# Router logits from stationary router weights, with w_out read in transposed column order

### Which function is being tuned?

```python
mixed = jnp.concatenate([rms_norm(o_a, out_norm_mla_g[l]),
                         rms_norm(o_b, out_norm_moba_g[l])], axis=-1)
x = x + mixed @ w_out[l]                                   # [256, 1024] @ [1024, 1024]
h2 = rms_norm(x, ffn_norm_g[l]).reshape(B * S, D)
...
g_logits = (h @ w_rg).astype(jnp.float32) + b_rg           # 4 columns
_, g_top = lax.top_k(g_logits, 1)
e_logits = ((h @ w_re).astype(jnp.float32) + b_re).reshape(T, N_GROUPS, EXPERTS_PER_GROUP)   # 32 columns
e_in_group = jnp.take_along_axis(e_logits, g_sel[:, None, None], axis=1)[:, 0]
e_vals, e_top = lax.top_k(e_in_group, EXPERT_TOPK)
...
x = x + hierarchical_moe(h2, ...)
```

### What does the change do?

The columns of `w_out` are taken in the order that `xn` needs, so that each half of the projection yields four whole blocks, and VectorE adds and writes contiguous blocks. The first tile is turned ahead of the last half of the projection. The router weights, with the gain `gf` folded in by GpSimd and padded to 64 columns, become the stationary side, for even and odd blocks in two column groups of 64; the transposed logits are copied out of PSUM, and a matmul with a 0/1 matrix adds the two groups and turns them back. The fourth `start_output` moves ahead of the rank matmuls, in place of `keep_busy(5, 5)`.

```diff
+        w_rT = y_sb[:, 0:KT * 64].rearrange("p (k n) -> p k n", k=KT)
+        pick_r = y_sb[:, KT * 64:KT * 64 + NG + NE]
+        logitT = u_sb[:, 0:S]
...
+            pool.wait_ge(s["pv_done"], 2 * H)
+            pool.wait_ge(s["wr_in"], 32)
+            pool.wait_ge(s["late_gains_in"], 16 * 5)
+            step(pool.memset(w_rT[:, :, :], 0.0))
+            pool.tensor_tensor(w_rT[:, :, 0:NG + NE], w_r[:, :, :], gf[:, :].unsqueeze(2).to_broadcast([P, KT, NG + NE]), ALU.mult)
+            pool.tensor_tensor(pick_r, const[:, CI:CI + NG + NE], const[:, CI + 64:CI + 64 + NG + NE], ALU.add).then_inc(s["wrT_ready"], 1)
...
             def project_out(g, t, banks, halves=(0, 1)):
                 for hf in halves:
                     for k in range(4 * g, 4 * g + 4):
-                        ins = pe_.matmul(B[banks[hf]][:, :], actT[:, k, t * P:(t + 1) * P], w_out[:, k, 512 * hf:512 * hf + 512],
+                        ins = pe_.matmul(B[banks[hf]][:, :].rearrange("p (j n) -> p j n", j=4), actT[:, k, t * P:(t + 1) * P],
+                                         w_out[:, k, :].rearrange("p (n j) -> p j n", j=KT)[:, 4 * hf:4 * hf + 4, :],
                                          start=(k == 4 * g), stop=(k == 4 * g + 3))
...
-            project_out(0, 1, (2, 3))
-
-            for t in range(NT):
-                pe_.wait_ge(s["x1_ready"], 2 * t + 2)
-                for hf in range(2):
-                    for k in range(4):
-                        ins = pe_.transpose(B[((0, 1), (6, 5))[t][hf]][:, k * P:(k + 1) * P], xn[:, t, 4 * hf + k, :], ident)
-                    ins.then_inc(s["hT_done"], 1)
-            pe_.wait_ge(s["wr_in"], 32)
-            for t in range(NT):
-                pe_.wait_ge(s["h2T_ready"], 2 * t + 2)
-                for k in range(KT):
-                    ins = pe_.matmul(B[(7, 4)[t]][:, 0:NG + NE], actT[:, k, t * P:(t + 1) * P], w_r[:, k, :], start=(k == 0), stop=(k == KT - 1))
-                ins.then_inc(s["logit_done"], 1)
+            project_out(0, 1, (2, 3), (0,))
+
+            def h_turn(t, hf):
+
+                pe_.wait_ge(s["x1_ready"], 2 * t + hf + 1)
+                for k in range(4):
+                    ins = pe_.transpose(B[((0, 1), (6, 5))[t][hf]][:, k * P:(k + 1) * P], xn[:, t, 4 * hf + k, :], ident)
+                ins.then_inc(s["hT_done"], 1)
+
+            def logits(t, hf):
+
+                pe_.wait_ge(s["h2T_ready"], 2 * t + hf + 1)
+                for k in range(4 * hf, 4 * hf + 4):
+                    c = 64 * (k % 2)
+                    ins = pe_.matmul(B[7][c:c + 64, t * P:(t + 1) * P], w_rT[:, k, :], actT[:, k, t * P:(t + 1) * P],
+                                     start=(k < 2), stop=(k >= KT - 2), skip_group_check=True)
+                return ins
+
+            h_turn(0, 0)
+            h_turn(0, 1)
+            project_out(0, 1, (2, 3), (1,))
+            pe_.wait_ge(s["wrT_ready"], 1)
+            h_turn(1, 0)
+            logits(0, 0)
+            logits(0, 1)
+            h_turn(1, 1)
+            logits(1, 0)
+            logits(1, 1).then_inc(s["logitT_done"], 1)
+            pe_.wait_ge(s["logitT_ready"], 1)
+            for t in range(NT):
+                pe_.matmul(B[4][:, 64 * t:64 * t + NG + NE], logitT[:, t * P:(t + 1) * P], pick_r, start=True, stop=True).then_inc(s["logit_done"], 1)
...
-            keep_busy(5, 5)
+            start_output(1, 1)
             pe_.wait_ge(s["rank_in"], 1)
...
-            start_output(1, 1)
             keep_busy(5, 4)
...
-                    x = x_sb[:, t, 512 * hf:512 * hf + 512]
+                    x = x_sb[:, t, :].rearrange("p (n j) -> p j n", j=KT)[:, 4 * hf:4 * hf + 4, :]
+                    out_part = B[banks[hf]][:, :].rearrange("p (j n) -> p j n", j=4)
...
-                        dve.scalar_tensor_tensor(out=xn[:, t, :, 64 * hf:64 * hf + 64], in0=permuted(B[banks[hf]][:, :]),
-                                                 scalar=r_o[:, t, 0:1], in1=permuted(x), op0=ALU.mult, op1=ALU.add).then_inc(s["x1_ready"], 1)
+                        dve.scalar_tensor_tensor(out=xn[:, t, 4 * hf:4 * hf + 4, :], in0=out_part,
+                                                 scalar=r_o[:, t, 0:1], in1=x, op0=ALU.mult, op1=ALU.add).then_inc(s["x1_ready"], 1)
...
-            add_group(0, 1, (2, 3), 6)
-            for t in range(NT):
-                for hf in range(2):
-                    turned(2 * t + hf, gf, ((0, 1), (6, 5))[t][hf], "hT_done", t, 4 * hf, "h2T_ready")
+            def h_turned(t, hf):
+
+                dve.wait_ge(s["hT_done"], 2 * t + hf + 1)
+                dve.tensor_copy(actT[:, 4 * hf:4 * hf + 4, t * P:(t + 1) * P],
+                                B[((0, 1), (6, 5))[t][hf]][:, :].rearrange("p (k n) -> p k n", k=4)).then_inc(s["h2T_ready"], 1)
+
+            add_group(0, 1, (2, 3), 6, (0,))
+            h_turned(0, 0)
+            h_turned(0, 1)
+            add_group(0, 1, (2, 3), 6, (1,))
+            h_turned(1, 0)
+            h_turned(1, 1)
+            dve.wait_ge(s["logitT_done"], 1)
+            dve.tensor_copy(logitT, B[7][:, 0:S]).then_inc(s["logitT_ready"], 1)
```

More of the change, by code:

```diff
@@ L219, in layer @@
             down_done y_dve y_act back_ready scat_done weight_ready nb_ready ovk_ready ovt_done ov_ready y_out
-            act_sq hot_half back_half y_stored dve_step act_step pool_step""".split()
+            wrT_ready logitT_done logitT_ready act_sq hot_half back_half y_stored dve_step act_step pool_step""".split()
         s = {n: sem(n) for n in names}
@@ L1050, in turned @@
                                   gain[:, k:k + 4].unsqueeze(2).to_broadcast([P, 4, P]), ALU.mult).then_inc(s[ready], 1)
-            def permuted(x):
-                return x.rearrange("p (n k) -> p k n", k=KT)
             dve.wait_ge(s["gx_in"], 16)
@@ L1170, in add_group @@
                     dve.wait_ge(s["outp_done"], first + hf + 1)
-                    x = x_sb[:, t, 512 * hf:512 * hf + 512]
+                    x = x_sb[:, t, :].rearrange("p (n j) -> p j n", j=KT)[:, 4 * hf:4 * hf + 4, :]
+                    out_part = B[banks[hf]][:, :].rearrange("p (j n) -> p j n", j=4)
                     if g == 1:
-                        dve.scalar_tensor_tensor(out=x, in0=B[banks[hf]][:, :], scalar=r_o[:, t, 1:2], in1=x,
+                        dve.scalar_tensor_tensor(out=x, in0=out_part, scalar=r_o[:, t, 1:2], in1=x,
                                                  op0=ALU.mult, op1=ALU.add).then_inc(s["x1b_ready"], 1)
@@ L1198, in _ @@
             for t in range(NT):
-                dve.wait_ge(s["logit_done"], t + 1)
+                dve.wait_ge(s["logit_done"], NT)
                 for dst, c0, c1 in ((glog[:, t, 0:NG], 0, NG), (elog[:, t, :], NG, NG + NE)):
-                    ins = dve.scalar_tensor_tensor(out=dst, in0=B[(7, 4)[t]][:, c0:c1], scalar=r_f[:, t:t + 1],
+                    ins = dve.scalar_tensor_tensor(out=dst, in0=B[4][:, 64 * t + c0:64 * t + c1], scalar=r_f[:, t:t + 1],
                                                    in1=b_row[:, c0:c1], op0=ALU.mult, op1=ALU.add)
```

### Where does the old version spend its time?

How to read it: one execution, slowest core, us unless ns; L and a number is a source line. 1 busy time by engine, 2 the same in 40 slices (tenths; PEclk the granted TensorE clock), 3 DMA queues, 4 the chain that set the end, 5 groups by cost and what they waited for, 6 DMA issues and landing times.

```text
span 376.3 us, 6183 instructions
## 1 busy us (share of the span) xinstructions
PE 343.6 (91%) x2296; PEld 199.9 (53%) x2296; DVE 142.3 (38%) x411; ACT 109.4 (29%) x291; POOL 34.9 (9%) x79
## 2 busy tenths in 40 slices
PE   6999999999999999999999999896795797799794
PEld 5444445558974456757465465642452264263561
DVE  2000866936753255338435252241251152123113
ACT  4003446455760035042231332211311131122220
POOL 0060855303300000000000000000000000000000
PEclk9899999999999998999999999998999699789999
DMA  8999300009729939379999999999999999999913
GB/s 276 369 416 432 120 0 2 1 16 409 263 80 418 360 106 377 113 283 376 416 375 396 422 418 418 415 419 418 418 415 421 418 418 415 420 418 420 411 66 115
DMA packets 24757, 117.31 MB, mean 312 GB/s; under 512 B 5664, under 2 KB 6048, under 8 KB 16288
## 3 DMA queue, kind: packets, MB, share of 16 engines
q1 hardware_dynamic: 24736, 117.02, 77.8%
HBM read 115.97 MB, written 1.05 MB: 311 GB/s over the span
## 4 chain that ended last, share of the span: by engine, by line
PE 67%; DMA 20%; SPq 4%; ACT 2%; DVE 2%; POOL 2%; issue 2%; DVEq 0%; POOLq 0%; ACTq 0%
DMA ring<-in_w_up 18%; PE bank L939 11%; PE bank L833 7%; PE bank L702 6%; PE bank L970 5%; PE bank L893 5%; PE bank L981 5%; PE bank L949 5%; PE bank L709 4%; PE bank L778 3%; SPq L273 3%; PE bank L683 2%; PE bank L871 2%; DMA ring<-in_w_in 2%; PE bank L731 1%
## 5 line engine op out<-in xcount | busy, mean ns | idle before, releaser
L939 PE MATMUL bank<-ring,x_sb 128*32 128x512 f32 x464 | 62.7, 663 | 18.6 <-DMA ring<-in_w_up 18.6
L1330 DVE COPY zone<-bank 32x256 f32<-32x256 f32 x64 | 26.7, 417 | 79.6 <-PE bank L970 79.1
L652 ACT COPY zone<-bank 128x512 f32<-128x512 f32 x32 | 18.7, 585 | 85.9 <-PE bank L939 84.3
L949 PEld LDWEIGHTS bank<-const,zone 128*128 128x128 f32 x256 | 31.6, 191 | 14.2 <-ACT zone L652 9.8
L939 PEld LDWEIGHTS bank<-ring,x_sb 128*32 128x32 f32 x464 | 13.5, 115 | 41.7 <-DMA ring<-in_w_up 19.6
L949 PE MATMUL bank<-const,zone 128*128 128x32 f32 x256 | 33.0, 273 | 2.1 <-ACT zone L652 2.1
L970 PE MATMUL bank<-ring,zone 128*32 128x256 f32 x480 | 32.8, 391 | 1.7 <-DVE zone L1323 1.7
L643 ACT COPY zone<-bank 32x256 f32<-32x256 f32 x64 | 23.3, 364 | 32.2 <-PE bank L970 31.8
L893 PE MATMUL bank<-zone,actT 128*128 128x128 f32 x256 | 32.3, 280 | 0.0
L893 PEld LDWEIGHTS bank<-zone,actT 128*128 128x128 f32 x256 | 29.8, 192 | 2.9 <-ACT zone L652 2.1
L981 PE MATMUL bank<-zone 128*128 128x512 f32 x64 | 29.5, 604 | 0.0
(11 more groups left out here) (217 smaller groups left out, 376.5 us busy)
## 6 DMA issues: line engine op xcount, KB each, us to landing
ring<-in_w_up SPq DMA_DIRECT2D x30, 1024.0 KB, 19.8
ring<-in_w_down SPq DMA_DIRECT2D x30, 1024.0 KB, 18.3
ring<-in_w_gate SPq DMA_DIRECT2D x29, 1024.0 KB, 17.7
ring<-in_w_in SPq DMA_DIRECT2D x8, 976.0 KB, 13.6
ring<-in_w_out SPq DMA_DIRECT2D x2, 2048.0 KB, 23.1
x_sb<-in_x SPq DMA_DIRECT2D x2, 512.0 KB, 4.1
zone<-in_w_gate SPq DMA_DIRECT2D x1, 1024.0 KB, 4.9
zone<-in_w_up SPq DMA_DIRECT2D x1, 1024.0 KB, 7.1
```

Source lines behind the costliest of these rows:

```text
L652: act.copy(u_sb, B[5][:, :]).then_inc(s["u_ready"], 1)
L939: ins = pe_.matmul(B[5][C * j:C * j + C, :].rearrange("p (g n) -> p g n", g=2), xg[:, k, C * i:C * i + C], weights[:, k, :, :], start=(k < ...
L949: ins = pe_.matmul(B[6][:, C * c:C * c + C], u_sb[:, P * c:P * c + P], const[:, CS:CS + C], start=True, stop=True)
L1330: ins = dve.tensor_copy(y_sb[C * i:C * i + C, 256 * q:256 * q + 256], B[7][C * q:C * q + C, 0:256])
```

### What were the times without the change?

| | |
|---|---|
| median of 3 runs | 379.88 us |
| span of the profiled execution | 376.3 us |
| TensorE matmul busy | 343.6 us (91%) |
| VectorE busy / ScalarE busy | 142.3 us (38%) / 109.4 us (29%) |
| moved by DMA | 117.31 MB, mean 312 GB/s |
| chain that ended last, shares | TensorE 67%, DMA 20% |
| granted clock of TensorE, 146 to 147 us | 0.50 |
| granted clock of TensorE, 151 to 153 us | 1.00 |
| DMA rate, 178 to 236 us | 408 GB/s |

### What happened to the run time?

The kernel now needs 7.6% more time.

The changed kernel takes 407.68 us (median of 4 runs, 405.78 to 409.03) against 379.35 us for the kernel before (4 runs, 377.68 to 379.93): a ratio of 1.0756 with a 95% interval of 1.0709 to 1.0803. It is 28.3 us slower by the medians. The profiled executions lie 406.9 - 376.3 = 30.6 us apart; that of the changed kernel was its longest run, at 409.03 us.

The account below looks back on a forecast made before the run. TensorE was taken to set the pace in the last projection, transfers after the router. 379.9 us before, plus 28.2 for strided passes, minus 1.3 for the shorter chain, gave 406.8, stated as 406; range 391 to 409 us.

Parts of the forecast that it names:

- That the projection is bound by TensorE and that its length goes straight to the end: Last projection, 109.55 to 137.99 us: TensorE runs 64 passes without a gap, 27.54 us; a shift of the router shifts the end.
- That the step of 32 bytes costs what the step of 512 costs: Projection's w_out read: each pass 0.87 us, as in the accumulators' start matmuls, instead of 0.43; 28.2 us more over 64 passes.
- The last step, from 406.8 down to 406 us: End of the sum: projection passes at full clock may come out a little below 0.87 us, so 406 instead of 406.8.
- reads "with gaps": Matmul's moving side: reads with gaps, seen in the start matmuls at 512 bytes, cost twice a contiguous pass.
- That the clock does not matter for a gapped pass: Start matmuls: passes 0.87 us apart at half clock, two taking 1.95 us at full clock, tail included; reads set the cost.
- The rival by which a step of 32 bytes runs at full rate: Projection: 32 bytes read at full rate, 512 slow for its own reason; kernel ends at 378.6 us; chance of faster 0.24.
- the one with half the penalty: Projection: the strided read costs only 14 us more, ending at 392.6 us; no chance of its own given.
- That the chain behind the projection gets shorter by 1.3 us: From the last projection pass through logits and ranks to the gather: 1.3 us of gain in all.
- The last addition was to be faster without its permuted write: VectorE's last addition behind the projection loses its permuted write, part of the shorter chain; no size of its own.
- the 6.2 forecast: Between the last projection pass and the logits: from 6.8 us to about 6.2, first tile turned and half the logits done early.
- where 0.7 was forecast: Between rank matmuls and gather: no start matmul stands there any more, 0.7 us less of waiting for the gather.

### Why was the prediction right, and where its sizes were off?

**The main cause.** The change reads the output projection's float32 weights, the moving side of the matmul, with a step of 32 bytes from column to column. That costs 0.92 us for each of the 64 passes in place of 0.43, 58.8 us in place of 27.5. With this read put into the kernel before, with the additions in its column order and nothing else of the change, it took 410.89 us against 378.32. With the read contiguous again in the changed kernel, the additions as before and the second tile's first turn behind the first tile's logits, it took 377.75 against 378.32 (ratio 0.9982, 0.9952 to 1.0012). What that kernel keeps of the change moves the time by no more than the measurement resolves.

**That the projection is bound by TensorE and that its length goes straight to the end: right.** The passes grew by 31.3 us, the stretch from the projection to the gather grew from 45.17 to 75.15 us, and the two profiled executions lie 30.6 us apart. From the gather to the end it is 221.6 us before and 222.3 after. Nothing was caught up in between, because the slots of the ring, into which the experts' weights stream, come free by the projection's own progress: the queue waited up to 29.3 us for it, 12.8 before, and from 162 to 170 us the transfers of the changed kernel moved 0 GB/s.

**That the step of 32 bytes costs what the step of 512 costs: right, and the size was a little low.** The prediction took the price of a pass, 0.87 us, from the matmuls that start the accumulators, whose moving side is read at a step of 512 bytes. Nothing in its rows showed that 32 bytes would cost the same; it gave a faster kernel, with the step of 32 bytes at full rate, a chance of 0.24. Measured side by side, a pass took 0.858 us at 512 bytes and 0.913 at 32, and in the projection itself 0.919. This is the term that was mis-sized: 28.2 us forecast, 31.3 measured. The last step, from 406.8 down to 406 us because a pass might come out below 0.87, went the wrong way.

The forecast of 406 us lies 1.7 us below the median of 407.68, and part of that closeness is luck. The sum stood on 379.9 us for the kernel before, whose median of four runs is 379.35, and the profiled executions lie 30.6 us apart where the medians lie 28.3 apart.

**Why it doubles.** Extra matmuls in the kernel before, with nine read patterns at full clock, separate the possible reasons. A pass of 512 columns took, contiguous, 0.430 us, every 8 bytes 0.452, every 16 bytes 0.897, every 32 bytes 0.913. Pairs of neighbours every 32 bytes cost 0.458 when both lie in one aligned 16-byte line and 0.898 when a border of such lines runs between them. So neither the gap nor its length decides, but whether two successive reads find the same 16-byte line. The prediction spoke of reads "with gaps", and that is too wide: every 8 bytes is a gap too, and costs 0.02 us a pass. The Trainium skill, page "SBUF — State Buffer", section "Door 1: The DMA port swizzle", says that SBUF has 16-byte cachelines and that full bandwidth needs at least two hits in a line. By that rule the projection's read, with one hit in a line, pays for every column, and the traces agree: 0.92 us against 0.43, while two hits in a line took 0.452 and 0.458.

**That the clock does not matter for a gapped pass: right for the step of 512 bytes, but the row at half clock showed no price.** The weight loads of the start matmuls in the changed kernel follow each other at the distance of a pass (start us, us, engine, line, operation, names, shapes, count):

```profile
175.36 0.21 PEld L899 LDWEIGHTS bank<-xn,const 128*128 128x128 f32 x1 [0.64 <-issue]
176.23 0.21 PEld L899 LDWEIGHTS bank<-xn,const 128*128 128x128 f32 x1 [0.66 <-issue]
...
177.96 0.31 PEld L899 LDWEIGHTS bank<-xn,const 128*128 128x128 f32 x1 [0.56 <-issue]
178.82 0.31 PEld L899 LDWEIGHTS bank<-xn,const 128*128 128x128 f32 x1 [0.56 <-issue]
```

That is 0.87 us at a granted clock of 1.00 (2.4 GHz) and 0.86 us at 0.50 (1.2 GHz). But at 0.50 a contiguous pass is as long. The input projection of the kernel before, over 512 contiguous columns, the first two lines at a granted clock of 0.50 and the last two at 1.00:

```profile
11.63 0.33 PEld L702 LDWEIGHTS bank<-ring,actT 128*128 128x128 f32 x1 [0.36 <-issue]
12.49 0.33 PEld L702 LDWEIGHTS bank<-ring,actT 128*128 128x128 f32 x1 [0.52 <-issue]
...
16.46 0.19 PEld L702 LDWEIGHTS bank<-ring,actT 128*128 128x128 f32 x1 [0.24 <-issue]
16.89 0.19 PEld L702 LDWEIGHTS bank<-ring,actT 128*128 128x128 f32 x1 [0.24 <-issue]
```

That is 0.86 us against 0.43. So the prediction's 0.87 us at half clock says nothing of a price for gaps; only the two passes at full clock, 1.95 us with their tail, did. The step of 32 bytes was measured at full clock alone.

The rival by which a step of 32 bytes runs at full rate, ending at 378.6 us, and the one with half the penalty, 392.6 us, are both excluded by the 0.92 us of the projection.

**That the chain behind the projection gets shorter by 1.3 us: right, 0.85 to 1.3 us by the traces.** Without the passes of the projection, the stretch from its start to the gather is 16.35 us after and 17.63 before, 1.28 us less. From the start of the projection to the gather the changed kernel needs 75.15 us; the kernel with the strided read and its additions alone needs 76.24, 1.09 us more. With the contiguous read on both sides it is 44.32 against 45.17, 0.85 us. The parts came out otherwise than forecast:

- One step was wrong. The last addition was to be faster without its permuted write, but it takes 1.13 to 1.15 us after as it took 1.13 before. Before the change its write already went in runs of 64 neighbours; it was the projection's result in PSUM and the residual `x_sb` that it read every 32 bytes. The change makes the write and the PSUM read contiguous, and leaves the residual's read as it was. The first head group's addition, which had been contiguous, went from 0.75 to 1.13 us, as it now reads and writes `x_sb` every 32 bytes; that one is off the path.
- From the end of the projection's last pass to the end of VectorE's first step on the logits it is 175.39 - 169.96 = 5.4 us, less than the 6.2 forecast. But turning the first tile ahead puts 0.88 us in front of the last passes, which the forecast does not name, so the net gain is 6.8 - 5.4 - 0.9 = 0.5 us. That it comes near the forecast 0.6 is in part luck: the two misses offset each other.
- All four start matmuls now stand ahead of the matmuls that count the ranks and hold TensorE for 6.98 us, and VectorE waits 2.60 us for the ranks (2.42 before). The gain is at the gather, which TensorE no longer reaches late: before the change it began 3.94 us behind the start of the rank matmuls (154.72 - 150.78), after it 2.98 (184.57 - 181.59), 0.96 us less where 0.7 was forecast.

How much of the total time these parts are worth stays open: the traces show about 1 us, and the interval of the run with the contiguous read reaches from 1.8 us faster to 0.5 us slower.

### What carries over to other kernels?

Lay out the moving side of a float32 matmul so that at least two neighbouring columns come from one aligned 16-byte line: a transposed order of columns taken through the access pattern looks free in the code and cost 31.3 us on 32 matmuls here. Before moving a permutation to another engine, look in the trace for an instruction that already reads with a gap and take its time for each element, in a stretch at full clock: here the start matmuls showed the price in advance there, while at half clock a contiguous pass takes as long. The permutation belongs where the engine has slack, or where the engine pays for it already: VectorE took 1.13 us for its addition either way.

### What did the runs show of the hardware that was not expected?

The step of 32 bytes is the dearest of those measured: 0.913 us a pass, against 0.897 at 16 bytes, 0.853 at 64 and 0.858 at 512. No run tells why 32 costs more than 64.

A step of 512 bytes costs nothing at half clock: a pass takes 0.86 us at a granted clock of 0.50, as a contiguous one does, and 0.86 to 0.87 at 1.00, where a contiguous one takes 0.430. So such a pass gains nothing when the clock rises.

VectorE feels a gap of 32 bytes too: its addition over 128x512 float32 took 0.75 us with everything contiguous, and 1.13 us with `x_sb` read and written every 32 bytes. It took 1.13 to 1.15 us with `x_sb` only read so and 1.13 with the PSUM operand read every 32 bytes as well, so the gap in the PSUM operand added nothing that shows. No run has that gap alone.
